# Four column norms of a decoder layer: the inverse root by a GpSimd power in place of ScalarE's logarithm and exponential

**Profiler page.** The page is one execution under the profiler, slowest core; times in us unless marked ns, Lnnn a source line. Parts: engine busy times, 40 slices in busy tenths (PEclk is TensorE's granted clock), DMA queues, the critical chain, the costliest instruction groups (busy, mean ns, idle before and its releaser), DMA issues.

```text
span 353.1 us, 7414 instructions; the slowest of 8 cores (349.9 to 353.1 us)
## 1 busy us (share of the span) xinstructions
PE 340.1 (96%) x2422; PEld 310.9 (88%) x2422; DVE 214.9 (61%) x471; ACT 156.1 (44%) x326; POOL 69.3 (20%) x105
## 2 busy tenths in 40 slices
PE   5999999999999999999999999999999999999992
PEld 5899989899999999968879997999999999998792
DVE  0799794347223244865568035488876766776964
ACT  3656712424402233853465115455543444553743
POOL 1334665416234170022212000000000000000003
PEclk9699999999999999999999999999999999999898
DMA  7997899232100099980000069999999999994001
GB/s 171 317 326 275 253 290 331 82 119 78 45 0 0 5 301 314 350 299 2 0 3 3 0 196 325 334 294 315 317 316 324 315 321 317 320 316 169 2 1 59
DMA packets 20061, 68.92 MB, mean 195 GB/s; under 512 B 2228, under 2 KB 3640, under 8 KB 20024
## 3 DMA queue, kind: packets, MB, share of 16 engines
q1 hardware_dynamic: 19448, 67.58, 59.2%
q10 hardware_dynamic: 576, 0.87, 1.0%
HBM read 67.92 MB, written 0.52 MB: 194 GB/s over the span
## 4 chain that ended last, share of the span: by engine, by line
PE 89%; DVE 4%; issue 2%; DMA 2%; ACT 1%; DVEq 0%; POOLq 0%; POOL 0%; SPq 0%; ACTq 0%
PE banks L1490 30%; PE banks L1573 27%; PE banks L1865 7%; PE banks L1772 4%; PE banks L1754 3%; PE banks L1898 3%; PE banks L1729 3%; PE banks L1739 2%; DMA x_second<-in_x_turned 2%; PE banks L1547 1%; PE banks L1723 1%; PE banks L1843 1%; PE banks L1631 1%; DVE part L1379 1%; PE banks L1651 1%
## 5 line engine op out<-in xcount | busy, mean ns | idle before, releaser
L1573 PEld LDWEIGHTS banks<-h_own,unit_slot 128*128 128x128 f32 x864 | 100.8, 190 | 2.1 <-issue 0.4
L1573 PE MATMUL banks<-h_own,unit_slot 128*128 128x130 f32 x864 | 102.0, 275 | 0.1
L1490 PE MATMUL banks<-w_kvl,x_part 128*128 128x336 f32 (+1 forms) x504 | 94.7, 349 | 3.2 <-ACT w_kvl L757 3.2
L1490 PEld LDWEIGHTS banks<-w_kvl,x_part 128*128 128x128 f32 x504 | 85.0, 192 | 11.6 <-issue 3.8
L1004 ACT ACTIVATE conv_acc<-up_normed,gains 128x128 f32<-128x128 f32 x44 | 19.4, 488 | 28.2 <-DVE up_normed L1375 28.1
L1865 PE MATMUL banks<-part,ffn_inner 128*128 128x512 f32 x88 | 27.8, 405 | 0.0
L1119 DVE SCALAR_TENSOR_TENSOR rope_products<-banks,rstd_x,rope_cos 128x512 f32<-128x512 f32 x8 | 6.0, 751 | 34.5 <-PE banks L1490 34.0
L788 ACT ACTIVATE lat_raw<-banks,rstd_x 128x160 f32<-128x160 f32 x8 | 3.2, 397 | 53.2 <-PE banks L1490 53.2
L1388 DVE SCALAR_TENSOR_TENSOR conv_acc<-up_normed,gains,conv_acc 128x128 f32<-128x128 f32 x88 | 25.1, 346 | 2.2 <-ACT conv_acc L1004 2.1
L739 POOL TENSOR_TENSOR rstd_row<-total_row,neghalf 128x1 f32<-128x1 f32 x2 | 1.1, 552 | 113.5 <-DVE total_row L1423 113.5
L1060 DVE SCALAR_TENSOR_TENSOR w_kvl<-w_raw,w_kvl 128x592 fp32r<-128x592 f32 x16 | 14.7, 928 | 11.3 <-ACT w_kvl L757 11.3
(11 more groups left out here) (229 smaller groups left out, 554.8 us busy)
## 6 DMA issues: line engine op xcount, KB each, us to landing
unit_slot<-in_units SPq DMA_DIRECT2D x98, 512.0 KB, 7.1
w_raw<-in_w_kvl SPq DMA_DIRECT2D x7, 596.0 KB, 10.7
x_row<-in_x_rows SPq DMA_DIRECT2D x8, 512.0 KB, 5.7
x_raw<-in_x_turned SPq DMA_DIRECT2D x6, 512.0 KB, 4.8
row_gains<-in_row_gains SPq DMA_DIRECT2D x2, 512.0 KB
mask_raw<-in_masks SPq DMA_DIRECT2D x1, 640.0 KB, 5.8
consts<-in_consts SPq DMA_DIRECT2D x1, 582.0 KB, 10.5
x_own<-in_x_own SPq DMA_DIRECT2D x1, 520.0 KB, 10.3
```

What stands on the lines that cost most here:

```text
L1490: last = pe.matmul(out, m.x[xi][t][:, k, :], m.w[wi][:, k, a:b], start=(k == 0 and xi + wi == 0), stop=(k == KD - 1 and (xi, wi) == end))
L1573: last = pe.matmul(out, w[:, k, :], acts[:, k, :], start=(k == 0), stop=(k == KD - 1))
```

**Starting point.**

| what | before |
|---|---|
| runs | 355.70 and 374.23 us (median 364.96) |
| the profiled execution: time / span of its slowest core | 354.82 / 353.1 us |
| spans of the cores | 349.9 to 353.1 us |
| granted TensorE clock, mean of each core | 0.981 to 0.994 |
| busy: PE / DVE / ACT / POOL | 340.1 / 214.9 / 156.1 / 69.3 us |
| chain that ended last: PE / DVE / issue / DMA / ACT | 89 / 4 / 2 / 2 / 1% |

**Reference program.**

```python
def rms_norm(x, g):
    xf = x.astype(jnp.float32)
    y = xf * lax.rsqrt(jnp.mean(xf * xf, axis=-1, keepdims=True) + EPS)
    return (y * g.astype(jnp.float32)).astype(x.dtype)
...
        h = rms_norm(x, g_pre_mix[i])                       # norm 1
        z = h @ w_in[i]
...
        q_m = (rms_norm(c_q, g_q_a[i]) @ w_uq[i])           # norm 2
...
        mix = jnp.concatenate([y_ret, y_mla], axis=-1) @ w_o[i]
        x = x + rms_norm(mix, g_post_mix[i])                # norm 3
        h = rms_norm(x, g_pre_ffn[i])                       # norm 4
        u = causal_depthwise_conv(h @ w_up[i], conv_w[i], conv_b[i])
        gate, up = u[..., :D_FF], u[..., D_FF:]
        f = (jax.nn.gelu(gate, approximate=True) * up) @ w_down[i]
```

**Change tried.** The four roots are no longer taken by ScalarE and VectorE. VectorE writes the mean plus epsilon when the sum is there, GpSimd raises it to the power of minus one half in one instruction over 130 columns, and VectorE waits for that. GpSimd's four powers stand at fixed places in its program. The four filler matmuls before the first gate product are left out (`X1_WAIT`), and the tile that held the logarithm now only holds the added squares.

```diff
-X1_WAIT = 4
+X1_WAIT = 0
...
# GpSimd
+    def root(nth):
+
+        pool.wait_ge(s.mean_ready, nth)
+        pool.tensor_tensor(m.norm, m.mean, m.neghalf[:, 0:1].broadcast_to([P, OWN]), ALU.pow).then_inc(s.root_ready, 1)
+
...
         if t + 2 < TILES:
             rstd_rows(s.x_sq, t + 2, m.sum_x, m.rstd_x, D_MODEL, s.x_rstd)
+        if t == 3:
+            root(1)
...
     pool.memset(m.qp_halo[PAD_ROWS:P].bitcast(F32), 0.0).then_inc(s.pads, 1)
+    pool.wait_ge(s.pads, 3)
+    root(2)
...
+    root(3)
     for i in POOL_X1:
         pool.wait_ge(s.mix_scaled, i + 2)
         pool.tensor_tensor(quarter(m.x1, i), quarter(m.mix_n, i), quarter(m.x_own, i), ALU.add).then_inc(s.x1_pool, 1)
+
+    root(4)
...
# ScalarE
-    def root(src, total, nth, width):
-
-        act.wait_ge(total, 1)
-        act.activation(m.root, src, ACT.Ln, scale=1.0 / width, bias=m.eps[:, 0:1]).then_inc(s.root_ready, 1)
-        act.wait_ge(s.root_ready, 2 * nth - 1)
-        act.activation(m.norm, m.root, ACT.Exp, scale=-0.5).then_inc(s.root_ready, 1)
-
...
-            root(ps[:, 7, 0:OWN], s.own_sum, 1, D_MODEL)
...
-    root(ps[:, 5, 0:OWN], s.cq_sum, 2, Q_RANK)
...
-    root(ps[:, 6, 0:OWN], s.mix_sum, 3, D_MODEL)
...
-    root(ps[:, 7, 0:OWN], s.x1_sum, 4, D_MODEL)
...
# VectorE
-    def newton(norm, mean, spare):
-
-        own(dve.tensor_tensor(spare, norm, norm, ALU.mult))
-        own(dve.scalar_tensor_tensor(spare, spare, -0.5, mean, ALU.mult, ALU.mult))
-        return dve.scalar_tensor_tensor(norm, spare, 1.5, norm, ALU.add, ALU.mult)
-
-    def rstd(src, nth, width):
-
-
-        dve.wait_ge(s.root_ready, 2 * nth - 1)
+    def rstd(src, total, nth, width):
+
+        dve.wait_ge(total, 1)
         dve.tensor_scalar(m.mean, src, 1.0 / width, EPS, ALU.mult, ALU.add).then_inc(s.mean_ready, 1)
-        dve.wait_ge(s.mean_ready, nth)
-        dve.wait_ge(s.root_ready, 2 * nth)
-        own(newton(m.norm, m.mean, m.root))
+        dve.wait_ge(s.root_ready, nth)
```

More of the change, by code:

```diff
@@ L264, in place @@
     m.sum_x, m.rstd_x, m.sum_lat, m.rstd_lat = (sb(n, TILES) for n in ("sum_x", "rstd_x", "sum_lat", "rstd_lat"))
-    m.norm, m.mean, m.root = (sb(n, OWN) for n in ("norm_own", "mean_own", "root_own"))
+    m.norm, m.mean, m.root = (sb(n, OWN) for n in ("norm_own", "mean_own", "added_own"))
     m.pe_turns = sb("pe_products", 2 * ROPE_DIM).rearrange("p (z n) -> p z n", z=2)
@@ L822, in scalar_program @@
     act.wait_ge(s.filled, 2)
-    own(act.activation(m.root[:, 0:1], m.ones[:, 0:1], ACT.Copy))
+    own(act.activation(m.lat_junk[:, 0:1], m.ones[:, 0:1], ACT.Copy))
     split_first(0)
@@ L1185, in vector_program @@
             add_blocks(m.h_own, s.own_sq, 1, s.own_added)
-            rstd(ps[:, 7, 0:OWN], 1, D_MODEL)
+            rstd(ps[:, 7, 0:OWN], s.own_sum, 1, D_MODEL)
             dve.wait_ge(s.gains_in, 16)
@@ L1193, in vector_program @@
     turned_lo(TILES - 2)
-    rstd(ps[:, 5, 0:OWN], 2, Q_RANK)
+    rstd(ps[:, 5, 0:OWN], s.cq_sum, 2, Q_RANK)
     times_gain(m.cq, lambda k: ps[:, 0, k * OWN:(k + 1) * OWN], G_Q, KQ, m.norm, s.cq_ready)
@@ L1342, in vector_program @@
             add_blocks(m.sq[:, 0:KD // 2, :], s.mix_sq, 2, s.mix_added)
-    rstd(ps[:, 6, 0:OWN], 3, D_MODEL)
+    rstd(ps[:, 6, 0:OWN], s.mix_sum, 3, D_MODEL)
     dve.wait_ge(s.mix_normed, KD)
@@ L1369, in vector_program @@
     add_blocks(m.sq, s.x1_sq, QUARTERS, s.x1_added)
-    rstd(ps[:, 7, 0:OWN], 4, D_MODEL)
+    rstd(ps[:, 7, 0:OWN], s.x1_sum, 4, D_MODEL)
     def norm_up(j):
```

**Forecast.** The prediction took TensorE to bound the kernel, with only the third norm in its way: +1.5 us for the later norm, -0.4 us for omitted fillers, +1.1 us on 355, given as 356.3 us, range 353.5 to 365.

**Outcome.** Slower: a run takes 25.1% more time than it did.

The changed kernel takes 445.67 us (median of 12 executions), the kernel before 356.08 us (median of 10). That is 89.6 us slower by the medians. Three of the ten executions of the kernel before took some 374 us, at a lower clock, and the ratio of 1.2509 (95% interval 1.2477 to 1.2541) is taken without executions of that kind. The profiled execution took 444.43 us, the span of its slowest core is 442.6 us against 353.1 before, so the spans differ by 89.5 us.

A forecast was written before the change was run, and what follows sets the result against it.

The forecast's parts named there:

- the price of the power: One GpSimd power over 130 columns, at each norm: estimated 3 us with columns overlapping; 1.5 us would break even.
- the worst tail: All norms: a power of 10 us costs 8 us at the third, 6 second, 5 fourth; about 374 us.
- The way from the power's length to the loss: A longer power delays TensorE only beyond each norm's slack; a 3 us power makes the third norm 1.5 us later.
- the third norm: Before the first gate product, the only norm in TensorE's way: 1.5 us later, less 0.4 us for omitted fillers.
- the second: Second norm: outputs end at 131.91 us, TensorE takes them at 133.35; a power up to about 4 us is free.
- the fourth: Fourth norm: some 2.7 us of slack, because three more feed-forward products lie between.
- the first norm: First norm: its outputs are needed far later, so no loss was counted.
- the opposite tail: Power pays its extra 0.36 us once: third root 0.6 us earlier, plus 0.4 us from omitted fillers, 354 us.

**Why the prediction was wrong.**

The forecast was 356.3 us, with a range to 365; the changed kernel takes 445.67 us, against 356.08 us before. The chances put 0.25 on slower by over 2%.

**The step that failed is the price of the power.** The forecast took a GpSimd power over 130 columns to cost 3 us, on the guess that the engine's loop overlaps columns, and it takes 21.1 us in every one of the four norms. It knew that this term was open, with bounds of under 1 and 47 us from the only rows at hand, powers of one column in 0.55 us beside a plain operation in 0.19 (0.55 is the shortest of eight, their median is 0.61), and settled near the low end; the worst tail that it priced was a power of 10 us. The measured price is a line, 0.38 us and 0.16 us for each column: 1.66 us for 8, 2.43 for 13, 4.49 for 26, 10.53 for 64, 21.1 for 130, and 32 partitions cost what 128 do. The difference of 0.36 us between the one-column power and the plain operation was thus about 0.2 us paid once and 0.16 paid for every column. One size can't tell the two apart.

**That the power is the main cause is shown by one swap.** With each power replaced by a plain product of the same shape at the same place, which leaves the root out, GpSimd took 0.40 us instead of 21.1, and the kernel took 376.47 us, against 443.87 us for the changed kernel and 376.77 us for the kernel before on the same chip. Hand-overs, order and the missing fillers cost nothing that this comparison shows.

**The way from the power's length to the loss was read rightly, except at norm 1.** A norm costs its power less the time that its place has free. The forecast had the third norm free up to 1.5 us, some 1.9 with the fillers left out; the trace after has 2.1 (21.1 less a wait of 19.0). At the second it had about 4, the trace has 5.1 (21.1 - 16.0). At the fourth it had 2.7 us over the old 1.5, the trace has 2.7 in all (21.1 - 18.4): the last thing that TensorE waits for there is VectorE's low-order part of the first down weights, 1.5 us later than the products that the norm itself scales, as it stands behind the norm in VectorE's queue. With 21.1 us in the forecast's own free times the three norms would have lost 53 us, and TensorE waited 53.4 us at them. At the first norm the forecast saw no loss, as its outputs are needed far later; but VectorE takes its work in order and stood still behind it for 21.7 us, GpSimd's next work stood behind it too, and TensorE waited 9.1 us for other tiles. With powers over 64, 26, 8 and 13 columns at the four norms, each just within what its place has free, the kernel took 376.46 us beside 376.06 us for the kernel before, though GpSimd still spent 19 us on them.

Two sums of the forecast are a little off, and neither decides it: 355 + 1.1 is 356.1 and not 356.3, and by its own free times a power of 10 us would cost 5.8 us at the fourth norm where it says 5.

**TensorE's clock was no term of the forecast.** In the changed kernel's trace TensorE's idle time makes 60.8 of the 89.5 us by which the span of the slowest core grew; for the other 28.7 us TensorE is busy longer. After each of the four waits its granted clock was 0.50, the 1.2 GHz level. The Trainium skill's page "TensorE: Matmul & The Clock Gate" (Part 1) gives an idle array that level, and the trace agrees. With filler matmuls in the waits these falls went away, and the time fell from 443.87 to 437.93 us on one chip, so the idling itself costs about 6 us there. In the changed kernel's trace core 0 shows the falls and is busy for 8.7 us longer than the slowest core was before. The slowest core, core 7, is busy for another 20 us, with a stretch at about 0.81 from 104 to some 257 us that core 0 does not have. From 200 to 230 us cores 0 and 1 had a granted clock of 1.00 and the other six 0.81. What sets off that stretch stays open. On the chip of the swap the kernel before took 376.77 us, and the changed kernel cost 67.1 us more instead of 89.6. So some 67 us are shown to come with the powers, 61 of them as waits; the other 22 us of the first comparison are not explained by a run.

**The gains promised in the opposite tail did not show.** With a cheap power the forecast had the kernel some 1 us faster, from an earlier third root and no fillers. With the plain product of 0.40 us it was 1.1 us slower than the kernel before on one chip and 0.3 us faster on another: no difference.

**What to carry to other kernels.**

Before moving a function to another engine, find its price for the size in hand: a row of one column can't tell what is paid once from what is paid for each, and when the bounds lie 50 times apart no point between them is a forecast. GpSimd's power costs by the column, and the same for 32 partitions as for 128, so a root is cheap there when the values lie along the partitions (0.55 us for 128 of them) and dear when they lie along the columns (21.1 us for 130), even if all 128 partitions hold the same number. For each wait that gets longer, ask also what else stands behind it in the queues of the waiting and the working engine, not only who reads the result.

**What the runs showed of the hardware.**

- A GpSimd power in float32 takes 0.38 us and 0.16 us for each column, with 32 partitions as with 128. A plain product over the same 130 columns takes 0.40 us in all, so the power is some 50 times dearer. The Trainium skill's "GPSIMD Engine Reference" (section 3.1) has about 2.6 cycles for each element of such a product; an estimate from it with the 1.2 GHz that the section uses is 0.28 us, and the row of 0.40 us, which holds the fixed part as well, is of that order.
- 40 us of GpSimd power beside other work did not slow the kernel by more than the runs differ: 376.46 against 376.06 us. Of these, 19 us stood at the four norms over fewer columns, and 21 us came after the fourth in a power that nobody waited for.
- A TensorE wait of 9 us was followed by a granted clock of 0.50 in the next 4 us, with none of it when fillers ran in the wait (1.00).
